# A retrieval step between the head pairs of a batch unit's attention: one core, a two-layer hybrid decoder step

## The chip, the cores and the metric

One core of a Trainium2 chip runs the whole program. The metric is the device time of one execution in microseconds (us), the median of the runs. A difference below about 0.5% (21 us) can't be told from the spread of the runs shown.

## What is computed

The reference is one inference step of a decoder with two layers. The tokens are 512 prompt tokens and 8 sequences of 4 new tokens each (the "batch"). Cut to what matters:

```python
def _layer(x, c, prior, ...):
    sh1, sc1, g1, sh2, sc2, g2 = silu(c) @ w_ada + b_ada
    h = rmsnorm(x, norm1_g) * (1 + sc1) + sh1
    proj = h @ w_in
    o_dn, new_s, new_conv = _deltanet(proj, ...)         # gated delta rule, 4 heads
    o_sw = _swa_prompt(q, k, v, sinks)                   # or, for the batch:
    o_sw = _swa_decode(q, k, v, k_buf, v_buf, sinks)     # 8 heads, 128 cached keys and values
    x = x + g1 * (concat([o_dn, o_sw]) @ w_out)
    h2 = rmsnorm(x, norm2_g) * (1 + sc2) + sh2
    return x + g2 * _peer(h2, wq, sub_keys, u_tab, v_tab)

def _sink_attend(q, k, v, mask, sinks):
    s = where(mask, einsum(q, k) * 64 ** -0.5, -inf)
    p = softmax(concat([s, sink]))[..., :-1]
    return einsum(p, v)

def _peer(h, ...):                                       # 8 heads x 16 experts of 16384 for each token
    eidx, gate = top-k over product keys
    a = gelu(einsum(h, u_tab[eidx])) * gate
    return einsum(a, v_tab[eidx])
```

Everything is float32. Each token fetches 128 rows of 4 KB of `u_tab` and 128 of `v_tab`.

## The kernel before

**Units.** A layer's tokens are 5 units of 128 rows: four tiles of the prompt and a fifth that holds the batch (8 sequences, 16 rows each, 4 of them real). Units 0 to 9 run one after the other; 4 and 9 are the batch units. A unit's attention half and projections are the "trunk".

**Rounds.** The retrieval of a unit is done in rounds of two experts for each of 128 tokens: 64 rounds for a prompt unit, 16 for a batch unit, 544 in all. A round is, on GpSimd, two gathers from `peer_u` (L557) and two from `peer_v` (L566); on VectorE the gate product of the round before (L1178) and two dot products (L1223); on ScalarE two diagonal matrices of the round before (L772) and a Gelu (L780); on TensorE, three rounds later (LAG), the sum over the experts (`add`, L1494 and L1496). ubuf and vbuf hold four rounds each (R), so GpSimd may issue the gathers of a round only when the dots of the round four before it and the sums of the slot are done. The rounds of one unit run during the trunk of the next.

**The order of the work** is written out by hand. Each engine's program for the trunk is a generator that yields the name of a seam at fixed places; between two seams `program` calls `step(i)` for the rounds that are due. How many of the 64 shares of a unit fall on each seam is a table (SHARE, BATCH_SHARE); `due` scales it to the rounds that the unit gets (52 in unit 4: rounds 164 to 215, 64 in unit 9: rounds 456 to 519). A seam is at the same place in the order of all four engines, and an engine does the steps of a seam before anything behind it. [...]

**The attention of a batch unit**, where the change is. TensorE computes the scores head by head (L1427, eight products for one head, one for each sequence's cached keys, and L1431 for the new keys): four pairs `hb` of heads, `kv` 0 and 1. Its operand Zm is a query matrix spread out by ScalarE (`expand`, L665) into one of two buffers of `hz`; a buffer is free again when TensorE has used it (z_used). Then VectorE adds the mask (L1035), finds the maximum (L1039) and subtracts it (L1042); ScalarE takes the exponential (L722, L723); VectorE sums (L1045); TensorE transposes the probabilities (L1264, `turn`); ScalarE copies and expands them (L727, L665); TensorE computes the products with the values head by head (L1443 for new ones and L1320, `expanded`, for cached ones), ended by L1449. VectorE scales them into `mix` (L1050). That releases, on SP's queue, the loads of the gate and norm rows into J (L446, L447), which SP issues behind the weight chunk wo1 and the keys. TensorE goes on with the output projection (L1459); VectorE waits for the J loads (L1058, L865), normalizes, and TensorE computes the queries of the retrieval (L1472).

**Seams there.** Before, none lies inside the scores or inside the value products. The seam "scores" is behind VectorE's L1042, behind TensorE's last score and ahead of ScalarE's exponential; "softmax" is behind the row sums on VectorE, behind the transposes on TensorE and ahead of ScalarE's copies; "pv" is behind the last value product and ahead of the transposes of mix.

## Time and profile before

| | us |
|---|---|
| median of 3 runs | 4198.94 |
| lowest and highest | 4195.53, 4215.01 |
| span of the profiled execution, first to last instruction | 4197.4 |
| TensorE busy (matmuls) | 3108.2 (74%) |
| VectorE busy | 2680.0 (64%) |
| GpSimd busy | 2332.5 (56%) |
| ScalarE busy | 1047.0 (25%) |
| moved by the DMA queues | 1513.50 MB, mean 361 GB/s |

The profiled execution has no time of its own beside its span; the span is 1.5 us below the median. The profile counts a float32 matmul as two records, so the 8 matmuls of a head are 16 records. In the slices one digit is a fortieth of the span (105 us). A row of a table of windows gives the stretch in us, its length, then for each engine shown its busy time and in brackets its number of instructions, in the order PE (matmuls), PEld (weight loads), DVE, ACT, POOL, then the granted clock of TensorE (1.00 is 2.4 GHz, 0.50 is 1.2 GHz), the busy share of the DMA engines and GB/s. A row of the timeline gives start and length, then engine, line, operation and tiles, and in square brackets the idle time ahead of it and what ended it.

### The profile page before, as it was taken

To read this page: it belongs to the slowest core of one execution; us is meant where nothing else is said; L and a number is where in the kernel's file an instruction comes from. 1 tells how busy PE (TensorE), PEld (TensorE's weight loads), DVE (VectorE), ACT (ScalarE), POOL (GpSimd) and SP (SyncE) were. 2 spreads that over 40 slices of the span, in tenths; PEclk is the share of its full clock that TensorE was granted. 3 is DMA by queue.
4 is the path that set the end of the run, shared out by engine and by line. 5 is a ranking of instruction groups with operands and counts; after the bars stand their busy time and mean duration, and the time that the engine had idled before them with its cause. 6 is when DMAs were issued, how large, how long until landed. Compare 5 with 4: busy or idle time off the path is not lost.

```text
span 4197.4 us, 53358 instructions
## 1 busy us (share of the span) xinstructions
PE 3108.2 (74%) x19028; PEld 1727.7 (41%) x19028; DVE 2680.0 (64%) x6304; ACT 1047.0 (25%) x2520; POOL 2332.5 (56%) x2218
## 2 busy tenths in 40 slices
PE   7888678767966877767777768866876687777656
PEld 4235335433623544644345334523542354355402
DVE  0334766876776687348758755876587658753664
ACT  0111322332142232113321312232223222212121
POOL 0000775576477467335763776577657764763456
PEclk9999788887978989688888998878887798787758
DMA  6645999999999999599999999999999999996998
GB/s 259 233 172 184 404 402 400 405 389 392 400 382 389 396 398 370 221 339 345 409 391 368 370 408 395 407 396 404 400 409 397 386 414 395 387 379 207 355 336 332
DMA packets 361992, 1513.50 MB, mean 361 GB/s; under 512 B 44888, under 2 KB 47064, under 8 KB 341216
## 3 DMA queue, kind: packets, MB, share of 16 engines
q0 software_dynamic: 316480, 1151.48, 70.8%
q1 hardware_dynamic: 39056, 301.71, 18.3%
q10 hardware_dynamic: 6192, 56.91, 3.6%
q8 instruction: 151, 2.47, 0.2%
q14 instruction: 113, 0.93, 0.1%
HBM read 1490.75 MB, written 21.22 MB: 360 GB/s over the span
## 4 chain that ended last, share of the span: by engine, by line
PE 29%; DVE 26%; DMA 21%; issue 11%; POOL 9%; ACT 3%; SPq 0%; DVEq 0%; ACTq 0%; POOLq 0%
DMA vbuf<-in_peer_v,idxs 12%; DVE ubuf L1223 8%; PE ACC L1494 6%; DMA ubuf<-in_peer_u,idxs 6%; PE B L1472 5%; POOL ubuf L557 4%; POOL vbuf L566 4%; PE ACC L1249 3%; PE B L1320 2%; PE B L1459 2%; PE B L1286 2%; DMA W<-in_w_big 1%; PE B L1427 1%; PE ACC L1500 1%; PE B L1293 1%
## 5 line engine op out<-in xcount | busy, mean ns | idle before, releaser
L557 POOL DMA_INDIRECT ubuf<-in_peer_u,idxs x1088 | 1165.7, 1071 | 1331.6 <-issue 720.2
L1494 PE MATMUL ACC<-vbuf,diag 64*64 64x512 f32 x4096 | 1251.0, 725 | 611.3 <-DMA vbuf<-in_peer_v,idxs 465.7
L566 POOL DMA_INDIRECT vbuf<-in_peer_v,idxs x1088 | 1149.0, 1056 | 503.5 <-issue 303.8
L1223 DVE CUSTOM_DVE_ANT_0 ubuf<-ubuf,h2p 128x1024 f32<-128x1024 f32 x960 | 1144.9, 1221 | 238.4 <-DMA ubuf<-in_peer_u,idxs 237.9
L1496 PE MATMUL ACC<-vbuf,diag 64*64 64x512 f32 x4096 | 1250.8, 726 | 0.0
L1494 PEld LDWEIGHTS ACC<-vbuf,diag 64*64 64x64 f32 x4096 | 281.3, 153 | 1322.3 <-issue 561.2
L772 ACT ACTIVATE diag<-ident,a 128x128 f32<-128x128 f32 x1024 | 355.2, 395 | 1136.9 <-DVE a L1178 1091.7
L780 ACT ACTIVATE a<-a 128x2 f32<-128x2 f32 x544 | 110.4, 203 | 875.9 <-DVE a L1223 864.2
L1286 PE MATMUL B<-hT,W 128*128 128x128 f32 x2560 | 307.5, 283 | 20.3 <-DMA W<-in_w_big 16.1
L1286 PEld LDWEIGHTS B<-hT,W 128*128 128x128 f32 x2560 | 300.7, 198 | 50.7 <-issue 23.2
L1472 PEld LDWEIGHTS B<-hT,W 128*128 128x128 f32 x2560 | 294.5, 195 | 38.1 <-issue 34.8
L1472 PE MATMUL B<-hT,W 128*128 128x128 f32 x2560 | 302.0, 280 | 0.0
L1496 PEld LDWEIGHTS ACC<-vbuf,diag 64*64 64x64 f32 x4096 | 276.5, 153 | 0.0
L1178 DVE TENSOR_TENSOR a<-a,gates 128x2 f32<-128x2 f32 x544 | 85.9, 158 | 155.4 <-ACT a L780 151.5
L1223 DVE CUSTOM_DVE_ANT_0 ubuf<-ubuf,hz 128x1024 f32<-128x1024 f32 x128 | 153.2, 1222 | 43.6 <-DMA ubuf<-in_peer_u,idxs 43.4
L1500 PE MATMUL ACC<-vbuf,diag 128*128 128x512 f32 x256 | 126.2, 641 | 49.0 <-DMA vbuf<-in_peer_v,idxs 25.8
L1459 PE MATMUL B<-W,hT 128*128 128x512 f32 x320 | 146.5, 618 | 14.7 <-ACT hT L739 14.7
L852 DVE TENSOR_TENSOR vbuf<-ACC,vbuf 9x512 f32<-9x512 f32 x24 | 16.3, 678 | 182.3 <-PE ACC L1249 182.3
L1249 PE MATMUL ACC<-ubuf,small 128*9 128x512 f32 x256 | 118.3, 617 | 15.5 <-DMA ubuf<-in_w_ada 15.5
L982 DVE TENSOR_TENSOR uT<-uT,B 128x512 f32<-128x512 f32 x50 | 34.4, 687 | 142.2 <-PE B L1367 141.9
L780 ACT ACT_TABLE_LOAD x95 | 121.9, 1283 | 1.7
L1074 DVE MAX8 v<-J 128x8 f32<-128x128 f32 x160 | 34.9, 279 | 136.0 <-ACT J L753 136.0
(264 smaller groups left out, 3854.4 us busy)
## 6 DMA issues: line engine op xcount, KB each, us to landing
W<-in_w_big SPq DMA_DIRECT2D x110, 2048.0 KB, 10.7
ubuf<-in_w_ada ACTq DMA_DIRECT2D x16, 2048.0 KB, 8.9
ubuf<-in_peer_u,idxs POOLq DMA_INDIRECT x1088
vbuf<-in_peer_v,idxs POOLq DMA_INDIRECT x1088
vbuf<-in_w_ada ACTq DMA_DIRECT2D x8, 2048.0 KB, 8.6
W<-in_w_misc SPq DMA_DIRECT2D x10, 1056.0 KB, 8.3
J<-dram_mod SPq DMA_DIRECT2D x10, 1024.0 KB
J<-dram_mod SPq DMA_DIRECT2D x10, 512.0 KB
```

The source lines that it names most:

```text
L557: g.indirect_dma_start(out=ubuf[:, i % R, e % G, :], out_offset=None, in_=ins["peer_u"], in_offset=off).then_inc(u_in[e % SLOTS_UV], 16)
L566: g.indirect_dma_start(out=vbuf[:, v // G % R, v % G, :], out_offset=None, in_=ins["peer_v"], in_offset=off).then_inc(v_in[v % SLOTS_UV], 16)
L772: last = A.activation(diag[:, i % R, j, :], pick[:], ACT.Copy, scale=a4[:, i % R, 2, j:j + 1])
L780: A.activation(a4[:, i % R, 1, :], a4[:, i % R, 0, :], ACT.Gelu).then_inc(gelu_sb, 1)
L1223: last = V.tensor_tensor_reduce(row, row, h2s[u], 1.0, 0.0, ALU.mult, ALU.add, a4[:, i % R, 0, j:j + 1])
L1249: last = T.matmul(ACC[n % 2][0:9, :], cT3[:, k, :], w[:, k, :], start=(k == 0), stop=(k == KC - 1))
L1286: last = T.matmul(B[2 + i][:, P * j:P * j + P], blocks(u, c)[:, j, k, :], hT[:, k, :], start=(k == 0), stop=(k == KC - 1))
L1459: last = T.matmul(B[i][:], hT[:, k, :], cols(u, f"wo{i}")[:, k, :], start=(k == 0), stop=(k == KC - 1))
L1472: last = T.matmul(B[(4, 5, 0, 1)[i]][:, P * j:P * j + P], blocks(u, f"wq{i}")[:, j, k, :], hT[:, k, :], start=(k == 0), stop=(k == KC - 1))
L1494: T.matmul(ACC[0][rows, :], diag[rows, i % R, j, rows], vbuf[rows, i % R, j, 0:512], start=first, stop=done, skip_group_check=True)
L1496: last = T.matmul(ACC[1][other, :], diag[rows, i % R, j, rows], vbuf[rows, i % R, j, 512:1024], start=first, stop=done, skip_group_check=True)
L1500: last = T.matmul(ACC[c][:], diag[:, i % R, j, :], vbuf[:, i % R, j, 512 * c:512 * c + 512], start=first, stop=done, skip_group_check=True)
```

## The change

For batch units a step of the retrieval can now stand between the head pairs of the scores (seams hb0, hb1, hb2: behind the first, second and third pair) and between the pairs of heads of the value products (pv0, pv1, pv2: behind heads 2, 4 and 6). The six shares come from scores (3 to 1), softmax (3 to 2), pv (2 to 0) and wo (3 to 2). On VectorE the seams hb0 to hb2 stand ahead of its wait for the scores, and pv0 to pv2 ahead of its wait for L1449. ScalarE expands one head pair's queries ahead of each seam. In prompt units the new seams have no share.

```diff
-            ks=1, rhs=2, sup0=0, sup1=0, sup2=0, sup3=0, state=2, scores=3, softmax=3, pv=2, wo=3, norm2=1,
+            ks=1, rhs=2, sup0=0, sup1=0, sup2=0, sup3=0, state=2, **{f"hb{i}": 0 for i in range(3)}, scores=3, softmax=3, **{f"pv{i}": 0 for i in range(3)}, pv=2, wo=3, norm2=1,
...
-BATCH_SHARE = SHARE | dict(misc=1, qkv=1, qk=2, kk=1, sup0=1, sup1=1, sup2=1, sup3=1)
+BATCH_SHARE = SHARE | dict(misc=1, qkv=1, qk=2, kk=1, sup0=1, sup1=1, sup2=1, sup3=1, hb0=1, hb1=1, hb2=1, scores=1,
+                           softmax=2, pv0=1, pv1=1, pv2=1, pv=0, wo=2)
...
@@ ScalarE
-                if batch:
-                    for hb in range(4):
+                for hb in range(4):
+                    if batch:
                         expand(swqT[:, hb, :])
-                yield "scores"
+                    yield f"hb{hb}" if hb < 3 else "scores"
...
-                yield "pv"
+                    yield f"pv{i}" if i < 3 else "pv"
...
@@ VectorE
+                for hb in range(3):
+                    yield f"hb{hb}"
                 wait("sc_ps", 1)
...
                 yield "softmax"
+                for i in range(3):
+                    yield f"pv{i}"
                 wait("pv_ps", 1)
...
@@ TensorE
+                    if hb < 3:
+                        yield f"hb{hb}"
                 last.then_inc(s["sc_ps"], 1)
...
+                    if hh in (1, 3, 5):
+                        yield f"pv{hh // 2}"
```

What falls where (rounds of the retrieval, before and now):

| seam | unit 4 before | unit 4 now | unit 9 before | unit 9 now |
|---|---|---|---|---|
| hb0, hb1, hb2 | none | 191, 192, 193 | none | 490, 491, 492 |
| scores | 191 to 193 | none | 490 to 492 | 493 |
| softmax | 194, 195 | 194, 195 | 493 to 495 | 494, 495 |
| pv0, pv1, pv2 | none | 196, 197, none | none | 496, 497, 498 |
| pv | 196, 197 | none | 496, 497 | none |
| wo | 198, 199 | 198, 199 | 498 to 500 | 499, 500 |

ScalarE's order in unit 4, from the square root behind the state to the exponential of the scores. Before:

```order
L665 COPY hz<-swqT 128x8x16 x4
L772 ACTIVATE diag<-ident,a 128x128 x2
L780 ACT_TABLE_LOAD
L780 ACTIVATE a<-a 128x2
L772 ACTIVATE diag<-ident,a 128x128 x2
L780 ACTIVATE a<-a 128x2
L772 ACTIVATE diag<-ident,a 128x128 x2
L780 ACTIVATE a<-a 128x2
L722 ACT_TABLE_LOAD
L722 ACTIVATE J<-J 128x2048
```

Now (line numbers of the changed kernel are one higher):

```order
L666 COPY hz<-swqT 128x8x16
L773 ACTIVATE diag<-ident,a 128x128 x2
L781 ACT_TABLE_LOAD
L781 ACTIVATE a<-a 128x2
L666 COPY hz<-swqT 128x8x16
L773 ACTIVATE diag<-ident,a 128x128 x2
L781 ACTIVATE a<-a 128x2
L666 COPY hz<-swqT 128x8x16
L773 ACTIVATE diag<-ident,a 128x128 x2
L781 ACTIVATE a<-a 128x2
L666 COPY hz<-swqT 128x8x16
L723 ACT_TABLE_LOAD
```

The three steps (diagonals and Gelu) moved from behind the four expansions to between them, and the table load of the exponential now follows an expansion.

TensorE's order in unit 4 at the second head of the value products. Before, head after head:

```order
L1443 MATMUL B<-kvtok,J 128x64
L1320 MATMUL B<-W,hz 128x64 x8
L1443 MATMUL B<-kvtok,J 128x64
L1320 MATMUL B<-W,hz 128x64 x8
L1443 MATMUL B<-kvtok,J 128x64
```

Now, with L1443 as L1450, L1320 as L1325 and L1494, L1496 as L1503, L1505:

```order
L1450 MATMUL B<-kvtok,J 128x64
L1325 MATMUL B<-W,hz 128x64 x8
L1503 MATMUL ACC<-vbuf,diag 64x512
L1505 MATMUL ACC<-vbuf,diag 64x512
L1503 MATMUL ACC<-vbuf,diag 64x512
L1505 MATMUL ACC<-vbuf,diag 64x512
L1503 MATMUL ACC<-vbuf,diag 64x512
L1505 MATMUL ACC<-vbuf,diag 64x512
L1503 MATMUL ACC<-vbuf,diag 64x512
L1505 MATMUL ACC<-vbuf,diag 64x512
L1450 MATMUL B<-kvtok,J 128x64
L1325 MATMUL B<-W,hz 128x64 x8
```

The eight products of a round moved in between the second and the third head; the same stands between the head pairs of the scores.

## Rows read from the trace of the kernel before

**Rows 1.** The page: span, and the slices of granted clock and of GB/s.

```profile
span 4197.4 us, 53358 instructions
...
PEclk9999788887978989688888998878887798787758
...
GB/s 259 233 172 184 404 402 400 405 389 392 400 382 389 396 398 370 221 339 345 409 391 368 370 408 395 407 396 404 400 409 397 386 414 395 387 379 207 355 336 332
```

**Rows 2.** Windows of unit 4: scores, rounds behind, value products, J loads, query projections.

```profile
1697.75:1724.06 26.31, 26.31 (x148) 26.09 (x152) 0.00 (x0) 0.60 (x2) 3.77 (x5) 0.50 0.60 244
...
1731.47:1739.53 8.06, 2.48 (x16) 0.51 (x16) 7.26 (x16) 3.98 (x10) 3.98 (x4) 0.63 0.29 88
...
1755.41:1786.75 31.34, 31.34 (x153) 31.32 (x154) 0.00 (x0) 2.76 (x8) 4.45 (x5) 0.50 0.31 123
...
1790.27:1830.58 40.31, 21.11 (x92) 8.47 (x84) 9.66 (x17) 5.44 (x14) 17.30 (x18) 0.80 1.01 262
1830.58:1889.94 59.36, 46.98 (x384) 36.44 (x384) 29.21 (x101) 11.72 (x29) 19.28 (x21) 0.87 1.02 417
```

**Rows 3.** Windows of unit 9: scores, value products, J loads.

```profile
3760.14:3786.46 26.32, 26.32 (x148) 26.09 (x152) 0.00 (x0) 0.59 (x2) 5.44 (x6) 0.50 0.68 276
...
3816.66:3845.98 29.32, 29.32 (x150) 29.27 (x154) 0.00 (x1) 3.72 (x11) 8.57 (x10) 0.54 0.56 222
...
3850.20:3887.74 37.54, 22.76 (x103) 8.73 (x92) 11.63 (x22) 5.43 (x15) 19.46 (x20) 0.86 1.01 256
```

**Rows 4.** Timeline of VectorE in unit 4, from the scores to the norm.

```profile
1724.06 0.69 DVE L1035 TENSOR_TENSOR J<-B,masks 128x512 f32<-128x512 f32 x1 [26.37 <-PE B L1431]
...
1731.39 0.15 DVE L1178 TENSOR_TENSOR a<-a,gates 128x2 f32<-128x2 f32 x1
...
1786.75 0.69 DVE L1050 TENSOR_TENSOR qkvT<-B,small 128x512 f32<-128x512 f32 x1 [32.69 <-PE B L1449]
...
1830.66 1.22 DVE L865 CUSTOM_DVE_ANT_0 h2p<-x 128x1024 f32<-128x1024 f32 x1 [10.88 <-DMA J<-dram_mod]
```

**Rows 5.** Timeline of ScalarE in unit 4, behind the scores.

```profile
1732.29 1.28 ACT L780 ACT_TABLE_LOAD   x1
...
1739.53 1.28 ACT L722 ACT_TABLE_LOAD   x1
1740.82 1.91 ACT L722 ACTIVATE J<-J 128x2048 f32<-128x2048 f32 x1
```

**Rows 6.** Timeline of VectorE in unit 9: the gate products of two successive rounds.

```profile
3796.50 0.16 DVE L1178 TENSOR_TENSOR a<-a,gates 128x2 f32<-128x2 f32 x1 [0.27 <-ACT a L780]
...
3799.22 0.16 DVE L1178 TENSOR_TENSOR a<-a,gates 128x2 f32<-128x2 f32 x1 [0.27 <-ACT a L780]
```

**Rows 7.** Windows of TensorE alone: one round at each clock; a burst and what followed.

```profile
1665.47:1667.42 1.95, 1.95 (x17) 1.00 0.90 267
1786.70:1790.12 3.42, 3.42 (x18) 0.50 0.68 196
3794.72:3797.93 3.21, 3.21 (x16) 0.58 0.01 3
3798.50:3801.80 3.30, 0.00 (x0) 0.97 0.67 195
```

**Rows 8.** Timeline of TensorE in unit 9: cached values of the first and third head.

```profile
3816.99 2.00 PE L1320 MATMUL B<-W,hz 128*128 128x64 f32 x16
...
3822.79 3.62 PE L1320 MATMUL B<-W,hz 128*128 128x64 f32 x16
```

**Rows 9.** Timeline of TensorE: its waits for value gathers in the query projections.

```profile
1881.87 0.61 PE L1494 MATMUL ACC<-vbuf,diag 64*64 64x512 f32 x1 [2.16 <-DMA vbuf<-in_peer_v,idxs]
...
1888.62 1.11 PE L1494 MATMUL ACC<-vbuf,diag 64*64 64x512 f32 x1 [5.66 <-DMA vbuf<-in_peer_v,idxs]
...
3899.82 1.11 PE L1494 MATMUL ACC<-vbuf,diag 64*64 64x512 f32 x1 [3.70 <-DMA vbuf<-in_peer_v,idxs]
```

**Rows 10.** The page: the queue of the gathers (packets, MB, share).

```profile
q0 software_dynamic: 316480, 1151.48, 70.8%
```

## The prediction

> **What bounds the kernel now.** I read the slices of the page first. The transfers run near 400 GB/s for most of the span, except around 1680 to 1990 us and 3780 to 3990 us [rows 1]: these are the attention stages of the two batch units, the only places that the change touches. The windows by stage show why. In the first batch unit the scores stage keeps TensorE busy for 26.3 us without a break at the low clock (0.50, so 1.2 GHz) while VectorE has no busy time and the transfers fall to 244 GB/s; the value products do the same for 31.3 us at 123 GB/s [rows 2]. The second batch unit repeats it [rows 3]. No retrieval step stands inside either stretch, so GpSimd gets no buffer back, and the four rounds of gathers that it may run ahead run dry.
>
> But idle transfers are not yet lost time. The timeline of VectorE shows what the stage waits for: VectorE waits 26.37 us for the scores (L1431), does masks and maximum, then the dot products of three retrieval rounds, and only afterwards ScalarE loads a table and takes the exponential; later VectorE waits 32.69 us for L1449, the end of the value products [rows 4, 5]. From there the gate and norm rows of J are loaded; they arrive 40.3 us after issue, and the projections of the retrieval queries stand behind them [rows 2, 4]. So the attention chain bounds these stretches, not the gathers; after them TensorE waits for value gathers, 2.16 and 5.66 us in the first unit and 3.70 in the second [rows 9]. The sum is a sum over this chain, up to the end of the query projections.
>
> **What moves.** No instruction of arithmetic is added. First unit (52 rounds over the 64 shares): three rounds that stood behind the scores now stand between the four head pairs, and the two that stood behind the value products now stand after heads 2 and 4. Second unit (64 rounds): three rounds go between the head pairs, one stays behind the scores; behind the softmax two stand and not three; three go into the value products (after heads 2, 4, 6), and of the five rounds behind them two remain. A round is, on each engine: on TensorE the 8 products of an older round, on VectorE a gate product and two dots, on ScalarE two diagonals and a Gelu, on GpSimd four gathers. The other eight units have no share at the new seams; I cost them at nothing.
>
> **Term 1, TensorE's rounds inside the product stretches: a cost.** TensorE is the engine waited for there, so each round lies on the path in full: 3 + 2 in the first unit, 3 + 3 in the second, 11 in all. In the places that they leave they cost nothing: behind the scores they ran beside VectorE's masks, behind the value products beside the J loads. The price of one is a window: 1.95 us at the high clock, 3.42 us at the low one [rows 7]. The stretches are at the low clock, so 3.42 us is the upper end. For the lower end: a burst of 3.21 us, alone, at a mean clock of 0.58 was followed by a stretch at 0.97 for 3.3 us [rows 7]. At the high clock the cached value products of a head (L1320, 16 records) take 2.00 us, at the low one 3.62 us [rows 8], so 3.3 us of high clock carry what takes 3.3 x 3.62 / 2.00 = 6.0 us, a saving of 2.7 us; a round that always buys this costs 3.42 - 2.7 = 0.7 us. I take the middle, 2.1 us: every other round wakes the clock for one such time. 11 x 2.1 = +23.1 us. (The Trainium skill, TensorE: Matmul & The Clock Gate, Loop structure matters more than you think, wants matmuls back to back and lets waits between them turn the engine cold. [...] No row here shows a round between two head pairs.)
>
> **Term 2, VectorE's rounds that leave the chain: a gain.** First unit: the three rounds begin at 1731.39 and the exponential at 1740.82 us; the last round's Gelu is directly ahead of the table load of 1.28 us [rows 4, 5]. Afterwards nothing stands between the subtraction and the exponential, and the table load has no round ahead of it: the load for the Gelu at 1732.29 us shows that one runs ahead of the wait, more than a microsecond before its activation [rows 5]. The 9.4 us shrink to a hand-over of about 0.2: -9.2 us. Second unit: one round stays, so the table load stays exposed; the pace of rounds is 3799.22 - 3796.50 = 2.72 us [rows 6], two leave the scores and one the softmax: 3 x 2.72 = -8.2 us. The moved VectorE rounds go into waits of 26.37 and 32.69 us, at 2.7 us each: covered several times. If u gathers came late there, ScalarE's Gelu would hold back the expansion of the next head behind it on its queue, and TensorE with it; but the gathers run four rounds ahead, and the rounds right behind the scores run without a wait for ubuf, at the pace of 2.72 us [rows 6].
>
> **Term 3, waits for gathers after the J loads: a gain.** A round moves 1151.48 MB / 544 = 2.1 MB [rows 10], 5.1 us at the 417 GB/s of the query projections [rows 2]. Two rounds (10.2 us) of the first unit and three (15.3 us) of the second are now brought while the transfers were at shares 0.31 and 0.56 [rows 2, 3], and no longer compete behind the J loads. That is more than TensorE's waits there, 2.16 + 5.66 = 7.8 and 3.70 us [rows 9], so I let these vanish: -11.5 us. Of the J loads themselves I take nothing off: they still share the queues with two rounds. Their issue on SP stands behind the end of the value products, so it only shifts with the chain.
>
> **The sum.** First unit 5 x 2.1 - 9.2 - 7.8 = -6.5 us, second 6 x 2.1 - 8.2 - 3.7 = +0.7 us, together -5.8 us. The span is 4197.4 us [rows 1], 1.5 us under the median of 4198.9, so I put the sum on the median: **4193 us**. With rounds at 3.42 us it is 37.6 - 28.9 = +8.7 (4207.6), at 0.7 us 7.7 - 28.9 = -21.2 (4177.7): these are the forecast's own ends. A measurement of this kernel can tell about 0.5% (21 us) from no change, so the forecast is "no change that can be measured".
>
> **Rivals.**
>
> A, the clock stays up. If the rounds, dense work of the whole array, hold the high clock through all four stretches, 26.3 + 31.3 + 26.3 + 29.3 = 113.2 us shrink by 2.00 / 3.62 to 62.5, and a round costs 1.95: -50.7 + 21.5 - 28.9 = -58.1 us, 4141 us. For it: a lone burst did raise the clock [rows 7]. Against: the value products of the second unit began at the high clock and lost it within two heads [rows 8], so the head products alone don't hold it, and they are two thirds of the time. The Trainium skill, TensorE: Matmul & The Clock Gate, What's actually happening, says that low is the default and activity releases it; the two rows agree with that, and leave open whether this mix is activity enough.
>
> B, the transfers bound the whole. Then idle transfer time is the currency: 5 rounds x 5.1 = 25.5 us are moved into it, and the stretches grow by 23.1 - 17.4 = 5.7 us: -19.8 us, 4179 us. For it: shares of 1.01 and 1.02 after the stretches [rows 2]. Against: the waits for gathers that could vanish on TensorE are only 11.5 us [rows 9].
>
> C, slower: the J loads. Every round runs at 3.42 us, so the end of the value products and with it the issue of the J loads comes 37.6 - 17.4 = 20.2 us later over both units, and the waits of term 3 don't shrink, because the weight chunks behind the J loads shift along and the gathers meet them again: +20.2 us, 4219 us. It decides once a round costs above 17.4 / 11 = 1.6 us and nothing is given back downstream. For it: the loads take 40.3 us at 262 GB/s with the share at 1.01 [rows 2]. Against: two to three rounds fewer are outstanding then.
>
> D, the terms cancel within a few us, because waits move elsewhere: 4199 us.
>
> **How the numbers follow.** Forecast 0.55, A 0.12, B 0.13, C 0.12, D 0.08. The predicted time is the forecast's, 4193 us. Faster by over 0.5% (under 4178): A, about half of B, little of the forecast: 0.20. Slower by over 0.5% (above 4220): half of C: 0.07. Within: 0.73. The range, 4162 to 4214 us, leaves out A at its full size and most of C, and takes in the forecast's own ends, B, and an A that holds the clock in a part of the stretches.
>
> **What would show it.** In the changed profile: VectorE's wait for the scores is split by three rounds, and the stretch from first to last head pair is 26.3 us plus 6 to 10; the exponential of the first unit follows the subtraction within 0.5 us; the value products take 31.3 us plus 4 to 7 in the first unit; GpSimd's idle times of some 30 us in both stretches break up; the transfers' share in the scores rises from 0.60 and 0.68 to 0.8 or more; TensorE's waits for vbuf in the first unit's query projections are near zero. Wrong if: the clock row of the stretches is well above 0.7 (A); head pairs wait for a diagonal or an expansion (ScalarE became the bound); the J loads take clearly more or less than 40 us; or VectorE's round between the pairs waits for ubuf.

## The result and the profile after

The changed kernel takes 4151.48 us (median of 4 runs, 4137.07 to 4161.94), the kernel before beside it 4206.98 us (4 runs, 4195.53 to 4215.93): ratio 0.9862, with a 95% interval of 0.9829 to 0.9894. It is faster by 1.4%; the forecast was no measurable change, and the time lies below the range. A second measurement (run again, below) gives 0.9848 [0.9820, 0.9877]. One execution of the kernel before, beside that second measurement, took 8469.71 us; the ratios leave it out, the median of 4207.79 us given for that chip below does not.

The page of the profiled execution, the slowest of the four (4161.94 us; span, clock and transfers by slices; line numbers are those of the changed kernel):

```profile
span 4160.1 us, 53358 instructions
...
PEclk9999788978977888898878888878887888798758
...
GB/s 263 228 178 176 401 396 394 401 391 395 395 383 382 407 381 368 301 364 364 408 393 350 377 400 398 410 390 402 398 399 391 393 399 385 385 376 331 325 341 332
```

Against [rows 1] two slices stand out: the 17th rises from 221 to 301 GB/s, the 37th from 207 to 331. These are the places of the two batch units.

Windows of the first batch unit: scores, value products, from L1055 to L866 (the stretch of the J loads), from L866 to the last query product:

```profile
1710.94:1737.73 26.79, 26.79 (x192) 20.59 (x192) 7.20 (x15) 5.94 (x14) 16.18 (x17) 0.78 1.01 409
1760.66:1781.17 20.51, 20.50 (x182) 17.56 (x178) 2.62 (x7) 4.11 (x13) 11.65 (x13) 1.00 0.99 373
1781.20:1813.84 32.64, 20.39 (x72) 8.59 (x72) 8.01 (x14) 4.63 (x11) 8.90 (x8) 0.86 1.01 256
1813.84:1865.29 51.45, 46.96 (x396) 37.54 (x399) 30.64 (x112) 11.61 (x29) 19.08 (x20) 0.92 1.02 414
```

The last two stretches of unit 4 in the kernel before, between the same instructions (the windows in [rows 2] have other ends), and the last one of unit 9:

```profile
1786.75:1830.66 43.91, 24.63 (x104) 9.57 (x104) 12.91 (x25) 6.34 (x17) 17.30 (x18) 0.77 0.98 257
1830.66:1892.60 61.94, 49.64 (x396) 38.29 (x398) 31.72 (x118) 11.72 (x29) 21.33 (x23) 0.86 1.02 417
...
3887.74:3947.18 59.44, 51.25 (x412) 39.36 (x415) 33.35 (x115) 12.29 (x32) 23.26 (x24) 0.86 1.01 403
```

The second batch unit of the changed kernel, the same four stretches:

```profile
3748.70:3775.50 26.80, 26.80 (x196) 20.66 (x200) 7.39 (x15) 4.76 (x13) 18.24 (x19) 0.78 1.02 415
3797.59:3820.22 22.63, 22.62 (x194) 18.21 (x194) 6.85 (x14) 5.85 (x20) 17.00 (x18) 1.00 0.96 360
3820.25:3858.35 38.10, 18.95 (x72) 7.91 (x72) 8.02 (x14) 4.63 (x11) 10.14 (x10) 0.84 1.02 282
3858.35:3911.55 53.20, 48.71 (x412) 38.15 (x415) 32.87 (x115) 12.30 (x32) 23.51 (x24) 0.92 0.99 386
```

Three things are to be seen. The scores hold three rounds more and take 26.8 us where they took 26.3, at a mean clock of 0.78 and not 0.50. The value products hold two and three rounds more and take 20.5 and 22.6 us where they took 31.3 and 29.3 [rows 2, 3], at 1.00 throughout. And the two stretches behind them are shorter, in unit 4 at the same GB/s: 32.64 us x 256 GB/s = 8.4 MB where it was 43.91 x 257 = 11.3 MB, and 51.45 x 414 = 21.3 MB where it was 61.94 x 417 = 25.8 MB.

The query projections can be read more closely from TensorE's own column, since its number of records is the same before and after (396 and 412). In unit 4 its idle time fell from 61.94 - 49.64 = 12.30 to 51.45 - 46.96 = 4.49 us, by the 7.8 us of the waits for v gathers [rows 9], and its busy time by 2.7 us, at a clock of 0.92 where it was 0.86. In unit 9 the idle time fell from 8.19 to 4.49 us, by the 3.7 us of the wait, and the busy time by 2.5 us. Nothing is left over.

TensorE within the scores of the first unit, window by window: pair, round, pair, round, pair, round, pair (length, busy time, granted clock, DMA share, GB/s):

```profile
1710.94:1718.23 7.29, 7.29 (x37) 0.50 1.02 412
1718.23:1721.85 3.62, 3.62 (x18) 0.50 0.98 411
1721.85:1726.16 4.31, 4.31 (x40) 0.89 1.03 415
1726.16:1728.04 1.88, 1.88 (x17) 1.00 1.03 410
1728.04:1731.91 3.87, 3.87 (x40) 1.00 1.03 410
1731.91:1733.79 1.88, 1.88 (x17) 1.00 1.04 407
1733.79:1737.73 3.94, 3.94 (x40) 1.00 1.00 397
```

The first pair and the first round are cold, that is at 0.50 (7.29 and 3.62 us); then the clock rises within the second pair and stays up to the end: a pair takes 3.9 us, a round 1.9.

VectorE's timeline in the first unit, answering to [rows 4], and ScalarE's exponential, answering to [rows 5]:

```profile
1737.77 2.48 DVE L1038 TENSOR_TENSOR J<-B,masks 128x512 f32<-128x512 f32 x4 [19.09 <-PE B L1436]
...
1742.90 2.28 DVE L1045 TENSOR_TENSOR J<-J,small 128x2048 f32<-128x2048 f32 x1
...
1781.20 0.69 DVE L1055 TENSOR_TENSOR qkvT<-B,small 128x512 f32<-128x512 f32 x1 [17.66 <-PE B L1458]
...
1800.88 1.29 DVE L1063 TENSOR_TENSOR h<-B,J 128x512 f32<-128x512 f32 x2 [13.90 <-DMA J<-dram_mod]
...
1813.84 1.23 DVE L866 CUSTOM_DVE_ANT_0 h2p<-x 128x1024 f32<-128x1024 f32 x1 [10.42 <-DMA J<-dram_mod]
```

```profile
1745.21 1.91 ACT L723 ACTIVATE J<-J 128x2048 f32<-128x2048 f32 x1 [17.56 <-DVE J L1045]
```

The exponential starts at 1745.21 us, 0.03 us after the subtraction ends (1742.90 + 2.28), with neither a round nor a table load ahead of it. VectorE's wait for the scores is 19.09 us (26.37 before), since three rounds now fill its beginning. In unit 9 VectorE also waited for u gathers within the scores (us in total, times, longest):

```profile
DVE ubuf L1228 <- DMA ubuf<-in_peer_u,idxs: 6.5, 2, 5.0
```

It cost the chain nothing: TensorE was busy for 26.80 of the 26.80 us.

**Where the time went.** The stages of each batch unit in us, between the same instructions in every kernel: scores; end of the scores to the transposes; to the first value product; value products; L1055 to L866 (J loads); L866 to the last query product.

| | scores | to turn | to values | values | J loads | queries | sum |
|---|---|---|---|---|---|---|---|
| before, unit 4 | 26.27 | 18.87 | 12.52 | 31.30 | 43.91 | 61.94 | 194.85 |
| after, unit 4 | 26.79 | 9.55 | 13.38 | 20.51 | 32.64 | 51.45 | 154.35 |
| before, unit 9 | 26.28 | 18.86 | 11.38 | 29.28 | 41.76 | 59.44 | 187.04 |
| after, unit 9 | 26.80 | 13.41 | 8.68 | 22.63 | 38.10 | 53.20 | 162.85 |

Together -64.7 us: TensorE's four product stretches -16.4, VectorE's rounds off the chain (the two columns "to turn" and "to values") -16.6, the J loads -14.9, the query projections -16.7. The span fell by 37.3 us only. The first batch unit of this execution began 13.2 us later than in the trace before (1710.94 against 1697.75 us), in a part that the change does not touch (in the other traces it began between 1695 and 1710 us), and from the end of the query projections of unit 4 to the scores of unit 9 it took 1883.4 us against 1867.5.

### The profile page after: what moved, and what is told of

The parts are those of the page before. It is cut to its first block, busy times and chain, and to the rows that moved or that the text cites. A ratio compares the mean times of both kernels' runs of the same rounds, so it can differ in the third digit from the quotient of the medians.

```text
span 4160.1 us, 53358 instructions
## 1 busy us (share of the span) xinstructions
PE 3070.1 (74%) x19028; PEld 1693.6 (41%) x19028; DVE 2678.8 (64%) x6304; ACT 1047.3 (25%) x2520; POOL 2351.2 (57%) x2218
## 4 chain that ended last, share of the span: by engine, by line
PE 29%; DVE 27%; DMA 20%; issue 11%; POOL 9%; ACT 4%; SPq 1%; DVEq 0%; ACTq 0%; POOLq 0%
DMA vbuf<-in_peer_v,idxs 11%; DVE ubuf L1228 9%; PE ACC L1503 6%; DMA ubuf<-in_peer_u,idxs 4%; POOL ubuf L558 4%; PE B L1481 4%; POOL vbuf L567 4%; PE ACC L1254 3%; PE B L1468 2%; PE B L1291 2%; DMA J<-dram_mod 2%; PE B L1325 1%; DMA W<-in_w_big 1%; PE B L1298 1%; DVE J L1084 1%
## 5 line engine op out<-in xcount | busy, mean ns | idle before, releaser
L558 POOL DMA_INDIRECT ubuf<-in_peer_u,idxs x1088 | 1184.8, 1089 | 1249.5 <-issue 686.1
L1503 PE MATMUL ACC<-vbuf,diag 64*64 64x512 f32 x4096 | 1251.4, 726 | 606.7 <-DMA vbuf<-in_peer_v,idxs 462.8
L1505 PE MATMUL ACC<-vbuf,diag 64*64 64x512 f32 x4096 | 1250.8, 726 | 0.0
L1503 PEld LDWEIGHTS ACC<-vbuf,diag 64*64 64x64 f32 x4096 | 282.8, 154 | 1310.2 <-issue 561.6
L1481 PEld LDWEIGHTS B<-hT,W 128*128 128x128 f32 x2560 | 291.7, 194 | 35.7 <-issue 33.3
L1505 PEld LDWEIGHTS ACC<-vbuf,diag 64*64 64x64 f32 x4096 | 278.0, 154 | 0.0
```

Of the source, the lines that this page charges most:

```text
L558: g.indirect_dma_start(out=ubuf[:, i % R, e % G, :], out_offset=None, in_=ins["peer_u"], in_offset=off).then_inc(u_in[e % SLOTS_UV], 16)
L1481: last = T.matmul(B[(4, 5, 0, 1)[i]][:, P * j:P * j + P], blocks(u, f"wq{i}")[:, j, k, :], hT[:, k, :], start=(k == 0), stop=(k == KC - 1))
L1503: T.matmul(ACC[0][rows, :], diag[rows, i % R, j, rows], vbuf[rows, i % R, j, 0:512], start=first, stop=done, skip_group_check=True)
L1505: last = T.matmul(ACC[1][other, :], diag[rows, i % R, j, rows], vbuf[rows, i % R, j, 512:1024], start=first, stop=done, skip_group_check=True)
```

## The experiments

Twelve further measurements were made (the changed kernel again and eleven others), each with the kernel before on the same chip. The stages of unit 4 / unit 9 in us:

| | ratio [95%] | scores | to turn + to values | values | J loads | queries |
|---|---|---|---|---|---|---|
| again | 0.9848 [0.9820, 0.9877] | 26.4 / 26.7 | 23.2 / 22.1 | 26.5 / 22.6 | 32.8 / 38.3 | 51.4 / 53.0 |
| hb_only | 0.9929 [0.9904, 0.9954] | 32.0 / 25.7 | 23.2 / 22.1 | 31.3 / 29.1 | 38.4 / 39.2 | 63.0 / 61.9 |
| pv_only | 0.9949 [0.9930, 0.9969] | 26.3 / 26.3 | 32.4 / 30.3 | 20.5 / 27.5 | 32.7 / 33.7 | 51.5 / 53.4 |
| fill_pv | 1.0021 [1.0002, 1.0039] | 26.3 / 26.3 | 32.3 / 30.3 | 26.9 / 30.2 | 42.4 / 37.0 | 61.9 / 62.1 |
| fill_hb | 1.0012 [0.9989, 1.0035] | 32.3 / 31.4 | 32.5 / 30.3 | 31.3 / 16.6 | 40.3 / 36.1 | 61.8 / 61.9 |
| pv_two | 0.9854 [0.9827, 0.9881] | 25.6 / 26.3 | 23.2 / 22.1 | 26.1 / 20.6 | 35.8 / 36.6 | 51.4 / 52.9 |
| pv_held | 0.9911 [0.9888, 0.9935] | 26.4 / 25.6 | 23.2 / 22.1 | 31.3 / 29.1 | 43.8 / 41.5 | 52.4 / 54.4 |
| soft5 | 0.9918 [0.9886, 0.9950] | 26.3 / 26.3 | 36.3 / 39.0 | 16.6 / 31.3 | 31.5 / 31.6 | 52.2 / 54.7 |
| more | 0.9894 [0.9872, 0.9916] | 26.8 / 26.3 | 23.0 / 22.1 | 22.5 / 24.4 | 33.4 / 41.1 | 51.8 / 53.9 |
| warm | 0.9828 [0.9797, 0.9858] | 21.2 / 21.2 | 21.7 / 22.1 | 20.5 / 25.9 | 31.4 / 36.8 | 52.3 / 54.5 |
| warm8 | 0.9850 [0.9830, 0.9869] | 21.2 / 21.2 | 23.2 / 22.1 | 26.2 / 25.9 | 30.0 / 35.7 | 52.6 / 53.4 |
| warm8_more | 0.9875 [0.9856, 0.9894] | 21.2 / 21.2 | 23.2 / 22.1 | 22.9 / 29.2 | 35.2 / 32.6 | 51.2 / 53.0 |

A profile is one execution; a clock that differs by chance from one to the next moves a stage by up to 15 us, so the ratios decide on sums and the stages on mechanisms. hb_only, pv_only, fill_pv and fill_hb ran on one chip (before 4193.21 us), again, pv_two, pv_held and warm on another (4207.79), more, warm8 and warm8_more on a third (4193.54), soft5 on a fourth (4197.89).

The kernel before, for comparison: 26.3 / 26.3, 31.4 / 30.2, 31.3 / 29.3, 43.9 / 41.8, 61.9 / 59.4.

**Two theories.** Clock: rounds between the heads keep TensorE at the high clock, and that is the gain. Transfers: rounds done earlier let GpSimd issue gathers while the queues are idle; fewer are outstanding at the J loads and behind them, and what comes there is shorter. Beside either stands term 2 of the prediction.

**One half each.** Only the rounds of the scores, in a table over the changed kernel:

```diff
-                           softmax=2, pv0=1, pv1=1, pv2=1, pv=0, wo=2)
+                           softmax=2, pv=2, wo=3)
```

> Only the rounds between the head pairs of the scores are moved (three in each batch unit); behind the value products all stands as before. Clock theory: the scores stretch with its three rounds takes about 26.8 us (26.3 before, without them), because from the second pair on the clock is high; the value products stay at the low clock, 31.3 and some 29 us; the chain gets VectorE's rounds out of the way, about 9 us in the first unit and 5 in the second; the J loads still take 40 us. Sum 10 to 20 us faster than before. Transfer theory (the gain is transfers brought into idle time): three rounds a unit, 6 x 5.1 = 31 us faster, less the stretch's growth; the clock plays no part. Chain theory of the prediction (rounds at 2.1 us): 5 to 10 us faster with a scores stretch of 32 us.

Only those of the value products:

```diff
-BATCH_SHARE = SHARE | dict(..., hb0=1, hb1=1, hb2=1, scores=1,
-                           softmax=2, pv0=1, pv1=1, pv2=1, pv=0, wo=2)
+BATCH_SHARE = SHARE | dict(..., scores=3,
+                           softmax=3, pv0=1, pv1=1, pv2=1, pv=0, wo=2)
```

> Only the rounds inside the value products are moved; the scores stand as before, without a round inside and with three behind. Clock theory: value products of about 20.5 us (31.3 before) in the first unit and 22.6 (29.3) in the second, with their two or three rounds inside, at a clock near 1.0; the issue of the J loads comes 17 us earlier over both units, and the J loads get shorter (32 and 37 us), since two to three rounds fewer of gathers stand beside them. Sum 30 to 40 us faster. Transfer theory: two and three rounds moved into idle transfer time, 5 x 5.1 = 25 us faster, whatever the clock. Prediction's sum: value products longer than before by 2.1 us a round, within 5 us of before.

4161.7 us (4154.07 to 4194.29) and 4165.72 us (4158.32 to 4176.27): gains of 0.7% and 0.5%, together 1.2%, where the whole has 1.4 to 1.5. hb_only shortens what lies directly behind the scores and leaves the query projections at 62 to 63 us; pv_only the reverse: 51.5 and 53.4. The profiled execution of hb_only is its slowest, and in its unit 4 the clock rose in the scores only behind the second round (32.0 us). By their sizes, 31.5 and 27.5 us, both gains lie nearer to what I had expected by the transfer theory (31 less the growth, and 25) than by the clock (10 to 20, and 30 to 40). The medians alone do not separate the two; the stages and the runs below have to.

**Activity without rounds.** Four products of constants, 128x512, at the places of the rounds, in the kernel before; what they write is never read. fill_pv in the value products, fill_hb the same between the head pairs, into B[4]:

```diff
                         expanded(out, lambda b: Vc[:, b, vcol - P:vcol - P + HD], False, True)
+                        if hh in (1, 3, 5):
+                            for _ in range(4):
+                                T.matmul(B[3][:], ident[:], masks[:, 0:4 * P], start=True, stop=True)
```

> The order of the kernel before, with four 128x512 products of constants into a free bank (about a round's worth of TensorE work, read by nobody) behind heads 2, 4 and 6 of the value products of the batch units. No round moves. Clock theory: the clock goes or stays high, the value products with their filler take 22 to 24 us and not 31.3 and 29.3, so work that computes nothing makes the kernel some 10 to 15 us faster; the J loads still take 40 us. Transfer theory and the prediction's sum: a pure cost, 6 x 1.95 to 6 x 3.42 = 12 to 20 us slower (or hidden in part).

> The order of the kernel before, with the same filler behind the first three head pairs of the scores of the batch units. Clock theory: the scores stretch with its filler takes about 27 us against 26.3, so no change within 3 us. Transfer theory and the prediction's sum: 6 to 10 us more in each unit, 12 to 20 us slower.

4197.59 and 4198.54 us, against 4193.21: nothing gained, where I had expected 10 to 15 us from fill_pv. Pair, filler, pair, filler in the value products of unit 4 (TensorE alone), and one filler in the timeline:

```profile
1753.86:1758.03 4.17, 4.17 (x40) 0.97 1.03 411
1758.03:1761.52 3.49, 3.49 (x11) 1.00 1.02 407
1761.52:1765.48 3.96, 3.96 (x38) 1.00 0.26 106
1765.48:1768.97 3.49, 3.49 (x11) 1.00 0.00 0
```

```profile
1765.48 3.65 PE L1448 MATMUL B<-masks,ident 128*128 128x512 f32 x8
```

The filler did raise the clock: the stretch ran at 1.00, and the head products alone took 26.9 - 3 x 3.49 = 16.4 us of it, where they took 31.3 before. But a filler takes 3.49 us at the high clock, and not the 1.9 us of a round for which I had taken it, so three of them eat 10.5 of those 14.9 us. In unit 9 the clock fell behind the first head and came back within the first filler; the stretch took 30.2 us against 29.3. In fill_hb the first filler took 6.1 us, most of it at 0.50, and the scores of unit 4 took 32.3 us. So the two runs show the clock theory's mechanism without any round or gather moved, and not its gain. The query projections stay at 62 us in both: what shortens them is not the clock of the stage ahead.

**Again, and the rounds held back.** The changed kernel once more; pv_two with no third round in the value products (pv2=0, pv=1); pv_held the same table, but TensorE's sums of pv0 and pv1 done only behind the last head, so that VectorE and ScalarE have the new order and TensorE does not:

```diff
-                if i >= LAG:
+                if held["on"]:
+                    held["rounds"].append(i - LAG)
+                elif i >= LAG:
...
+                while held["rounds"]:
+                    add(held["rounds"].pop(0))
```

> The changed kernel once more, beside the kernel before and the others of this call, for a tighter ratio: 0.980 to 0.991 by its first measurement. All theories say the same; it is the yardstick of the next three.

> The changed kernel, but the second batch unit has two rounds inside its value products and one behind them (the first batch unit is unchanged). Clock theory: the two rounds stand behind heads 2 and 4, the last four heads have none, as in the first unit; the value products of the second unit take about 20.6 us (22.6 less a round), the sum is within 4 us of the changed kernel. Transfer theory: one round less in idle time, up to 5 us slower than the changed kernel.

> As pv_two, but TensorE holds its products of the two rounds back until the last head's value products are done; VectorE, ScalarE and the u gathers of these rounds stay where the change put them. Clock theory: without dense work between the heads the clock falls to low within two heads of the start and stays there; the value products take 29 to 31 us, and the kernel loses 12 to 25 us against pv_two. Transfer theory: the u gathers still come early, the v gathers late; a loss of at most 10 us, with the value products' own pace unchanged. Chain theory (each round on TensorE is a cost on the chain): a gain of some 4 to 8 us against pv_two.

4145.78 (4123.47 to 4154.06), 4145.91 (4136.23 to 4155.93) and 4168.0 us (4164.99 to 4174.94). The third round made no difference, and holding the sums back costs 22.1 us against pv_two, in the 12 to 25 us that I had expected by the clock and above the 10 by the transfers. The value products, J loads and query projections of pv_held, and GpSimd's first gather behind the value products:

```profile
1751.71:1783.01 31.30, 31.30 (x154) 31.28 (x151) 2.45 (x5) 4.06 (x13) 3.87 (x4) 0.50 0.32 118
1783.06:1826.90 43.84, 24.80 (x104) 9.65 (x104) 8.01 (x15) 4.53 (x11) 16.95 (x17) 0.77 1.00 261
1826.90:1879.26 52.36, 47.80 (x392) 37.47 (x392) 30.16 (x106) 11.62 (x29) 19.34 (x20) 0.91 1.01 415
```

```profile
1785.77 1.13 POOL L567 DMA_INDIRECT vbuf<-in_peer_v,idxs  x1 [29.28 <-PE ACC L1509]
```

31.30 us at 0.50 and 43.84 us of J loads, both as before the change; GpSimd had 4 instructions in the value products and 17 in the J loads, where the changed kernel has 13 and 8. TensorE's sum is what frees vbuf: GpSimd stood 29.28 us at a v gather, and the u gathers behind it in its order stood too. So the round on TensorE is what lets the gathers of both kinds go early. Yet the query projections keep their gain (52.36 us), with no wait for v gathers.

**Warm starts.** The changed kernel with 10 products of constants ahead of TensorE's wait for the state's output and 16 (warm) or 8 (warm8) ahead of its wait for the exponential, both never read:

```diff
+                if batch:
+                    for _ in range(10):
+                        T.matmul(B[4][:], ident[:], masks[:, 0:4 * P], start=True, stop=True)
                 wait("dn_done", 1)
...
                 yield "scores"
+                if batch:
+                    for _ in range(8):
+                        T.matmul(B[4][:], ident[:], masks[:, 0:4 * P], start=True, stop=True)
                 wait("sc_exp", 1)
```

(This is warm8; warm has 16 in the second place.)

> The changed kernel with filler (products of constants into a free bank) where TensorE waits anyway in the batch units: 10 of 128x512 ahead of the scores (it waits some 6 us there for L1032) and 16 ahead of the transposes of the probabilities (it waits some 10 us for the exponential). Clock theory: the first head pair takes 4 us and not 7.3, the round behind it 1.95 and not 3.7, the transposes 2.1 and not 3.5: about 6 us in each unit, 8 to 13 us faster than the changed kernel. Transfer theory: no change, within 3 us. If the filler runs past the wait, slower by what it overlaps.

> The changed kernel with 10 filler products of constants (128x512, never read) ahead of the wait for VectorE's scores input and 8 ahead of the wait for the exponential. If a cold start of each product stretch is what is left of the clock's price, the first head pair takes about 4 us and not 7.3, the first round 1.95 and not 3.7, the transposes are short, and the stage from the transposes to the value products 8 us instead of 13 in the first unit: 8 to 13 us below the changed kernel, without the overrun that 16 fillers had. If the fillers only delay what they stand ahead of, no gain: within 5 us of the changed kernel.

warm 4135.69 us (4112.93 to 4144.52), 10 us below the changed kernel on its chip, with runs and intervals that overlap; warm8 4134.16 us (4126.91 to 4137.69), the lowest median, though on a chip where the kernel before is faster too, so that its ratio is no lower than that of again. The scores take 21.19 us in both units of all three kernels with this filler; in warm8:

```profile
1700.81:1722.00 21.19, 21.19 (x194) 16.61 (x193) 5.20 (x12) 3.99 (x12) 14.53 (x15) 1.00 1.02 415
3725.98:3747.17 21.19, 21.19 (x197) 16.62 (x198) 5.75 (x12) 3.08 (x11) 16.00 (x18) 1.00 1.02 414
```

The cold start of the scores is thus worth 5.2 to 5.6 us in each unit of after and again. The filler ahead of the exponential did not help: 16 run past the wait (to turn 13.77 and 15.64 us, not 9.55 and 13.41), 8 left the way from the transposes to the value products at 13.6 and 8.7 us, where I had expected 8 in the first unit, and the value products at 26.2 and 25.9 us. The changed kernel shows 20.5 and 26.5 us in unit 4 and 22.6 twice in unit 9.

**One round more.** pv1=2, wo=1, alone and with the filler of warm8:

```diff
-                           softmax=2, pv0=1, pv1=1, pv2=1, pv=0, wo=2)
+                           softmax=2, pv0=1, pv1=2, pv2=1, pv=0, wo=1)
```

> The changed kernel with one more round at pv1 and one less at wo (first unit three rounds in the value products in place of two, second unit four in place of three). By the transfer theory one round's gathers less stand behind the J loads: the J loads 2 to 4 us shorter in each unit, against one round of 1.95 us at the high clock in the value products (3.42 at the low one): 0 to -4 us in all, 4140 to 4150. By the theory that only the clock gives the gain, the value products stay at 20 to 27 us plus 1.95, the J loads do not change: +4 us. By the theory that the query projections take 52 us whenever a round is brought ahead of the J loads and no matter how many, the stage behind the J loads stays at 51 to 54 us.

> Both edits. If they act on different stages (clock at the start, transfers at the J loads), their gains add: 8 to 17 us below the changed kernel, some 4130 to 4138. If both work on the same wait (a warmer start only makes the gathers outstanding at the J loads more), the sum is no better than the better one of the two.

4148.04 us (4138.54 to 4164.11) and 4142.1 us (4136.63 to 4147.54), the latter 8 us above warm8 on the same chip; the former was not run beside the changed kernel. In more no stage behind the value products is shorter than in after; in warm8_more the J loads of unit 9 are 3.1 us shorter than in warm8 and those of unit 4 5.2 us longer. The last two stretches of unit 9 in more:

```profile
3799.73:3840.80 41.07, 18.67 (x56) 7.96 (x56) 5.57 (x10) 3.73 (x8) 7.96 (x8) 0.74 1.02 301
3840.80:3894.73 53.93, 49.45 (x412) 38.25 (x415) 32.91 (x115) 12.31 (x32) 23.48 (x24) 0.91 0.90 340
```

The queries still take 53.93 us although the transfers are at 0.90: TensorE is busy for 49.45 us of it. The stage hangs on TensorE, and further gathers brought ahead buy nothing there. That holds for the changed kernel already: in all traces with query projections of 51 to 55 us they are TensorE's busy time plus 4.5 to 4.6 us, at shares of 0.90 to 1.02 alike. My expectation of 2 to 4 us less in the J loads was wrong.

**Ahead of the J loads, but not between heads.** In the kernel before, the two rounds of seam pv behind the softmax:

```diff
-BATCH_SHARE = SHARE | dict(misc=1, ..., sup3=1)
+BATCH_SHARE = SHARE | dict(misc=1, ..., sup3=1, softmax=5, pv=0)
```

> The kernel before with the two rounds of seam pv put behind the softmax (in both units), so that they are ahead of the J loads but not between heads. Transfer theory (fewer gathers outstanding when the J loads and the query projections begin): the query projections take 51 to 54 us as in the changed kernel, and TensorE has no wait for vbuf there, while the value products stay at the low clock (27 to 31 us) but for a few us at their start; the chain ahead of the value products grows by up to 2 x 2 x 2.72 = 10.9 us, against some 18 us less behind it: 4182 to 4195 where before is 4193. Clock theory (rounds between the heads give the whole of the gain): query projections at 60 us, J loads as before, and the kernel slower than before by 5 to 11 us.

4167.27 us (4147.05 to 4176.19) against 4197.89: 0.8% faster with no round in any product stretch. By the transfer theory I had expected up to 11 us less, by the clock theory 5 to 11 us more; it is 31 us less. The value products of unit 4, then value products, J loads and query projections of unit 9:

```profile
1762.68:1779.26 16.58, 16.57 (x146) 16.45 (x146) 0.00 (x0) 3.72 (x11) 9.58 (x11) 1.00 1.02 404
...
3808.26:3839.56 31.30, 31.30 (x150) 31.22 (x146) 0.00 (x0) 2.76 (x8) 10.36 (x12) 0.50 0.58 229
3839.60:3871.17 31.57, 23.63 (x88) 10.22 (x88) 10.47 (x20) 5.42 (x14) 6.68 (x8) 0.82 0.94 228
3871.17:3925.83 54.66, 50.07 (x412) 38.58 (x416) 33.05 (x113) 12.41 (x32) 28.74 (x29) 0.90 1.02 413
```

In unit 9 the clock stays at 0.50 for the whole of the value products, and all the same the J loads take 31.57 us (41.76 before) and the queries 54.66 (59.44). No round stands between heads here, so this is the effect of the rounds' place ahead of the J loads alone. It costs 4.9 and 8.8 us on the chain ahead (to turn + to values 36.3 and 39.0 us against 31.4 and 30.2). In unit 4 the value products ran at 1.00 from end to end, with no round among them, which adds to the gain of that execution; how much of the 31 us it makes is not shown.

**The clock in all fourteen traces.** The value products of unit 4 in again, up to the rise of the clock and behind it (TensorE alone):

```profile
1751.60:1764.20 12.60, 12.60 (x61) 0.50 0.83 296
1764.20:1778.09 13.89, 13.89 (x123) 1.00 0.87 292
```

The first round there ends 11.6 us into the stretch, and the clock rises at 12.6. In 22 product stretches (scores or value products) the clock was at 0.50 when the first round or filler began. In 21 of them it was back at 1.00 within that round or at most 1.1 us behind its end, in the remaining one (hb_only, scores of unit 4) it was back 1.0 us behind the second round; and in all 22 it stayed there up to the end of the stretch. Of the 18 product stretches with nothing between the heads, 16 ran at 0.50 up to their end: 13 from their start, and three value products of unit 9 (before, hb_only, pv_held) from 2.5 to 2.7 us on. So a round does not keep the clock up; it brings it back, and the pairs behind it run high.

## Why the prediction was wrong

**The step that failed most is term 1.** It took 11 rounds in the product stretches as +23.1 us; the stretches became 16.4 us shorter: +0.5 and +0.5 in the scores, -10.8 and -6.7 in the value products, an error of 39.5 us. The price of a round itself was near its bounds (3.62 cold, 1.9 warm). The step that failed is what a round gives back: I let it wake the clock for 3.3 us, read from one burst on an engine that idled otherwise [rows 7], with 0.7 us a round as the best end. In the runs the clock, once a round has brought it up, stays up across the pairs that follow, the last one included, so that one round gives back far more than its cost. "The lower end" was no lower end. What a round does to the clock is shown in both directions: fill_pv raises it with products that move no gather, and pv_held, with the same products behind the last head, runs at 0.50 for 31.30 us. The Trainium skill (TensorE: Matmul & The Clock Gate, Loop structure matters more than you think) warns of waits between matmuls; here TensorE was busy without a break at 0.50 for 31.30 us before, and lone rounds among those products raised the clock to 1.00. None of those rounds or heads waited, so the section does not bear on what happened here, neither on the 0.50 before nor on the 1.00 after. pv_held shows the price of the missing rounds in TensorE's order (22.1 us in the median), in which clock and earlier gathers are mixed.

**Term 2 was right.** -17.4 us predicted, -16.6 measured. Scores to transposes: -9.3 and -5.5 us against -9.2 and 2 x 2.72 = -5.4. Softmax to values in unit 9: -2.7, as said. Unit 4 became 0.9 us longer there, which I had at 0. VectorE's rounds were covered, and TensorE waited for no expansion and no diagonal; but in the scores of unit 9 VectorE did wait for ubuf, 6.5 us, within the time in which TensorE was busy anyway.

**Term 3 was right for what it priced, and the stage shrank by more.** The waits for v gathers vanished (0 us in both units), and TensorE's idle time fell by exactly their 7.8 and 3.7 us. The stage shrank by 10.5 and 6.2 us because its busy time fell too, by 2.7 and 2.5 us for the same records: 0.92 of the clock in place of 0.86. [rows 9] had the sign of it, records of 1.11 us behind the waits of 5.66 and 3.70 us and of 0.61 behind that of 2.16: TensorE came back cold from the longer ones, and the term took the waits alone. hb_only, fill_pv and fill_hb (62 us) on one side and pv_only, pv_held and soft5 (51 to 55 us) on the other show that it hangs on the rounds brought ahead of the J loads, whatever the clock in the value products; the first three still have waits for v gathers of 5.6 to 7.8 us there, the others none.

**"Of the J loads themselves I take nothing off" was wrong:** -11.3 and -3.7 us. They were a stage with the share at 1.01, and gathers not issued there shortened it: 18 GpSimd instructions fell to 8 in unit 4, 20 to 10 in unit 9. In soft5 it is 43.9 to 31.5 and 41.8 to 31.6 us. It is no rule for every gather: in more, with 4 and 8 instructions, the stage took 33.4 and 41.1 us.

**The rivals.** A (clock up, 4141 us, chance 0.12) came nearest in its number, and its ratio of 4141 to 4199, 0.986, is even the measured one. That is in part luck, since it did not come about as it was worked out: it wanted -29.2 us from the clock net of the rounds (-50.7 + 21.5), and got -16.4, because both scores stages start cold (their pairs took 19.4 us in unit 4, not 14.5, and their first round 3.62); what made up for it is J loads and queries, which A left at term 3's. B (idle transfers are the currency, 4179 us, 0.13) had the other mechanism right and lacked the clock. Each was right on one half; I weighed them as alternatives and had no case in which both hold, which would have been 4141 less what B adds to term 3 (25.5 - 11.5 = 14 us), 4127 us. C fell: the share did rise to 1.01 in the scores, but the J loads got shorter, not later. Of the four signs named for being wrong, three came true: a clock row well above 0.7 (0.78 and 1.00), J loads clearly shorter, and a VectorE round between the pairs that waited for ubuf. The 0.2 for "faster" and the lower end of 4162 came from weighing them apart.

**What is open.** Why the clock is high at the start of some value products and low at the start of others is not settled: that is what makes 20.51 or 26.49 us out of one and the same order (after and again, unit 4). Nor is it settled why, with nothing between the heads, they ran at 1.00 up to the end in fill_hb unit 9 (16.57 us) and soft5 unit 4 (16.58), and not in the eight others. In the traces here they took 20.5 to 29.2 us with rounds between the heads, and with neither rounds nor filler there 29.1 to 31.3 us or, twice, 16.6. So the split of the gain between clock and transfers differs from execution to execution, and the -16.4 us above are of one. Between the two batch units the changed kernel took 15.9 us more than before in its first trace and 9.2 us more in again; hb_only took 1866.7 us, fill_hb, whose query stage is unchanged, 1875.5 us, so this need not be a consequence, and its cause is not shown. Whether warm or warm8 beats the changed kernel isn't shown: warm's ratio of 0.9828 lies in the interval of again, measured beside it, and warm8's of 0.9850 in those of after and again.

## What to carry to other kernels

Where a wide window shows an engine busy without a break beside a DMA share of 0.3 to 0.6, and the stages behind it are at 1.0, look for work to move there that frees buffers for the transfers. Price the later stages one by one. Where a compute engine is what is waited for (the query projections), the gain is the named waits plus what its clock gives back without them, and it ends at that engine's own busy time, here 47 to 50 us plus 4.5. Where a load is what is waited for (the J loads), look at how many bytes no longer stand beside it; a share of 1.02 alone does not tell the two apart.

Read the clock of a busy stretch from the trace: a busy engine may be running at half speed, and lone larger products in it can bring the clock back. When two rivals rest on different resources, price them together as a case of its own.

## What the runs showed of the hardware

TensorE can be busy for 100% of 31.30 us and stay at 0.50, in a stretch of small products (128x64, 16 records of which take 3.62 us). With 128x512 or 64x512 products among them, the same ones run at 1.00 (1.95 us) from 1.0 us behind the first of these at the latest, in all 18 value-product stretches that had them, and stay there after the last. In the changed kernel:

```profile
1773.01 1.95 PE L1325 MATMUL B<-W,hz 128*128 128x64 f32 x16
...
1779.04 1.95 PE L1325 MATMUL B<-W,hz 128*128 128x64 f32 x16
```

The last round of unit 4 ended at 1772.7 us; the four heads behind it, up to 1781 us, are all at 1.95 us. I had read [rows 8], where the clock is lost within two heads, as the rule.

Number and length of products do not give their price: a round (16 records of 64x512, weights 64*64) took 1.88 us at 1.00, a filler (8 records of 128x512, weights 128*128) 3.49 us.

The query projections of unit 4 took TensorE 46.96 us at 0.92 without waits for gathers and 49.64 us at 0.86 with 7.8 us of them, for 396 records each. The same split runs through all fourteen traces: clocks of 0.90 to 0.93 where there was no such wait, 0.84 to 0.87 where there was.
